# Expert retrieval with 24 row slots, eight of them in the weight ring, and the search for the next rows moved between the value rows of VectorE

**Trace summary.** How to read it: one execution, slowest core, us unless ns; L and a number is a source line. 1 busy time by engine, 2 the same in 40 slices (tenths; PEclk the granted TensorE clock), 3 DMA queues, 4 the chain that set the end, 5 groups by cost and what they waited for, 6 DMA issues and landing times.

```text
span 3383.9 us, 30582 instructions
## 1 busy us (share of the span) xinstructions
PE 2367.8 (70%) x9831; PEld 1541.1 (46%) x9831; DVE 1768.1 (52%) x3782; ACT 702.8 (21%) x1328; POOL 1118.7 (33%) x1103
## 2 busy tenths in 40 slices
PE   6997999989799899833455533389985554333555
PEld 3454778875598677621222211156765222111222
DVE  2343657663376221467565677522126656776654
ACT  1241334332233143110011110112601111100111
POOL 2000000000000000056666666730004666666675
PEclk9998999989799899966777766789998777667777
DMA  8251675632143522489999899953235999999997
GB/s 250 83 192 50 255 292 215 203 137 100 50 175 125 192 100 77 147 304 353 342 346 336 325 333 342 391 191 103 97 124 192 348 330 332 333 351 347 344 333 284
DMA packets 263140, 797.54 MB, mean 236 GB/s; under 512 B 20793, under 2 KB 23065, under 8 KB 262976
## 3 DMA queue, kind: packets, MB, share of 16 engines
q0 software_dynamic: 151264, 542.69, 43.9%
q1 hardware_dynamic: 110736, 250.62, 20.5%
q10 hardware_dynamic: 976, 2.22, 0.2%
HBM read 793.60 MB, written 1.84 MB: 235 GB/s over the span
## 4 chain that ended last, share of the span: by engine, by line
PE 56%; DVE 22%; POOL 7%; issue 7%; DMA 5%; DVEq 2%; ACT 1%; ACTq 0%; POOLq 0%
PE bank L585 24%; PE bank L1031 10%; PE bank L813 8%; POOL big L524 7%; DVE hT L1816 7%; PE bank L830 7%; DVE xn L1816 7%; DMA big<-in_expert_u,picks 2%; DVEq L1311 1%; DMA big<-in_expert_v,picks 1%; PE bank L605 1%; PE bank L726 1%; DMA ring<-in_w_ff 1%; DVE ring L1759 1%; DVE xn L1338 1%
## 5 line engine op out<-in xcount | busy, mean ns | idle before, releaser
L1031 PE MATMUL bank<-big,hT 128*128 128x512 f32 x1536 | 697.7, 617 | 857.4 <-ACT hT L1300 857.4
L1031 PEld LDWEIGHTS bank<-big,hT 128*128 128x128 f32 x1536 | 303.6, 199 | 1251.5 <-ACT hT L1300 878.9
L524 POOL DMA_INDIRECT big<-in_expert_u,picks x512 | 543.7, 1062 | 832.6 <-DVE picks L1803 617.4
L524 POOL DMA_INDIRECT big<-in_expert_v,picks x512 | 532.3, 1040 | 315.5 <-issue 147.6
L1848 DVE SCALAR_TENSOR_TENSOR xn<-big,dots,xn 128x1024 f32<-128x1024 f32 x128 | 165.2, 1290 | 486.1 <-DMA big<-in_expert_v,picks 481.6
L585 PE MATMUL bank<-hT,ring 128*128 128x256 f32 x1792 | 406.3, 385 | 6.9 <-ACT hT L1209 3.1
L585 PEld LDWEIGHTS bank<-hT,ring 128*128 128x128 f32 x1792 | 341.1, 193 | 54.1 <-issue 8.5
L1816 DVE CUSTOM_DVE_ANT_0 xn<-big,gate 128x1024 f32<-128x1024 f32 x256 | 313.8, 1226 | 83.9 <-DMA big<-in_expert_u,picks 53.9
L1816 DVE CUSTOM_DVE_ANT_0 hT<-big,gate 128x1024 f32<-128x1024 f32 x256 | 313.1, 1223 | 22.6 <-DMA big<-in_expert_u,picks 15.8
L1581 DVE TENSOR_TENSOR w_lo<-ring,w_hi 128x1024 fp32r<-128x1024 f32 x192 | 233.7, 1222 | 147.2 <-ACT w_hi L1201 145.9
L585 PE MATMUL bank<-ring,hT 128*128 128x512 f32 (+1 forms) x736 | 294.7, 560 | 8.0 <-DVE hT L1395 4.4
(11 more groups left out here) (257 smaller groups left out, 2710.2 us busy)
## 6 DMA issues: line engine op xcount, KB each, us to landing
ring<-in_w_ff SPq DMA_DIRECT2D x48, 2048.0 KB, 7.6
ring<-in_w_in SPq DMA_DIRECT2D x26, 2048.0 KB, 8.9
ring<-in_w_mod SPq DMA_DIRECT2D x24, 2048.0 KB, 11.6
ring<-in_w_out SPq DMA_DIRECT2D x8, 2048.0 KB, 7.7
ring<-in_w_query SPq DMA_DIRECT2D x8, 2048.0 KB, 11.3
big<-in_expert_u,picks POOLq DMA_INDIRECT x512, 6.3
big<-in_expert_v,picks POOLq DMA_INDIRECT x512, 6.2
ring<-in_w_diff_o SPq DMA_DIRECT2D x2, 2048.0 KB, 7.5
```

Of the source, the lines that this page charges most:

```text
L524: pool.indirect_dma_start(out=expert[s], out_offset=None, in_=tables[v], in_offset=bass.IndirectOffsetOnAxis(ap=picks[:, t, k:k + 1], axis=0),
L1031: last = nc.tensor.matmul(outs[half][:, :], diag[:, n, :], expert[j][:, half * CH:(half + 1) * CH], start=False, stop=False, skip_group_ch ...
```

**Starting point.**

| | us |
|---|---|
| median of 3 runs (lowest, highest) | 3376.49 (3376.47, 3379.39) |
| the profiled execution's own time | 3385.86 |
| its span in the trace | 3383.9 |
| retrieval of layer 0, first row issued to last product begun | 1422.2 to 2239.8 |
| retrieval of layer 1, the same | 2558.9 to 3362.7 |
| mean granted TensorE clock, share of full | 0.848 |

**Reference program.**

```python
def peer_ffn(h, w_query, sub_keys, expert_u, expert_v):
    q = (t @ w_query).reshape(T, PEER_HEADS, 2, PEER_HALF)
    s = jnp.einsum('thpd,pnd->thpn', q, sub_keys).astype(jnp.float32)
    top_s, top_i = lax.top_k(s, PEER_TOPK)
    cand_s = (top_s[:, :, 0, :, None] + top_s[:, :, 1, None, :]).reshape(T, PEER_HEADS, PEER_TOPK * PEER_TOPK)
    cand_i = (top_i[:, :, 0, :, None] * N_KEYS + top_i[:, :, 1, None, :]).reshape(T, PEER_HEADS, PEER_TOPK * PEER_TOPK)
    best_s, best_pos = lax.top_k(cand_s, PEER_TOPK)
    experts = jnp.take_along_axis(cand_i, best_pos, axis=-1).reshape(T, PEER_HEADS * PEER_TOPK)
    gates = jax.nn.softmax(best_s, axis=-1).reshape(T, PEER_HEADS * PEER_TOPK)
...
        act = jax.nn.gelu(jnp.einsum('td,ted->te', tb, expert_u[eb]).astype(jnp.float32), approximate=False)
        return jnp.einsum('te,ted->td', (gb * act).astype(tb.dtype), expert_v[eb])
```

**Change tried.**

1. The retrieval gets 24 slots: the 16 of `big` (their order turned by 4 instead of 8 places) and 8 lent by ring slots 0 and 1. Row g of the layer (0 to 511) uses slot g % 24 up to row 479, and the last 32 rows go round the 16 slots of `big` alone.
2. GpSimd waits in batches of 4 rows instead of 8, for the last reader of the slots of these four, and only where the number grew since the last wait. The wait for the scores moves from row 8 to row 12.
3. Chunk 0 of a layer now waits for a new semaphore, `lent_free`. GpSimd raises it after a drain, once before the layers (behind the bias and mask loads) and once at the end of each layer's issues. Chunks 1 to 3 stand behind chunk 0 in SP's queue.
4. The six pieces of the next stage's search all go behind the value rows of DVE (r = 3, 7, 11, 15, 19, 23); the calls behind the u rows and before `weighed` are gone.
5. Waits and slots of PE, ACT and DVE are numbered by row (`nth_use`, `freed_p`, `slot_of`) instead of by run; the arithmetic instructions and their order are otherwise the same.

```diff
-ROWS = 16
-HALF = ROWS // 2
+SLOTS_OWN, SLOTS_LENT = 16, 8
+ROWS = SLOTS_OWN + SLOTS_LENT
+BATCH = 4
...
-        expert = [big[:, (j + ROWS // 2) % ROWS * D:((j + ROWS // 2) % ROWS + 1) * D] for j in range(ROWS)]
+        expert = [big[:, (j + 4) % SLOTS_OWN * D:((j + 4) % SLOTS_OWN + 1) * D] for j in range(SLOTS_OWN)]
+        expert += [ring[:, j // 4, j % 4 * D:(j % 4 + 1) * D] for j in range(SLOTS_LENT)]
...
+        TOTAL, NP = 2 * LAT * PICKS, 12
+        LENT_UNTIL = TOTAL - 2 * SLOTS_OWN
+
+        slot_of = [g % ROWS if g < LENT_UNTIL else (g - LENT_UNTIL) % SLOTS_OWN for g in range(TOTAL)]
+        uses_of = [slot_of.count(s) for s in range(ROWS)]
+        nth_use = [slot_of[:g + 1].count(slot_of[g]) for g in range(TOTAL)]
+        by_pe = [g // SPAN % 2 == 1 and g % 4 != 3 for g in range(TOTAL)]
+        freed_p = [sum(by_pe[:g + 1]) for g in range(TOTAL)]
+        freed_v = [g + 1 - freed_p[g] for g in range(TOTAL)]
...
+        def row_before(g):
+
+            return max((o for o in range(g) if slot_of[o] == slot_of[g]), default=None)
...
                     sp.wait_ge(chunk_used, l * CHUNKS_B + CHUNKS_A + max(0, c - SLOTS + 1))
                     sp.nop(nofuse=True)
+                    if c == 0:
+                        sp.wait_ge(lent_free, l + 1)
+                        sp.nop(nofuse=True)
...
+            pool.drain().then_inc(lent_free, 1)
             with pool.Fori(0, LAYERS) as l:
...
+                    for value in range(2):
+                        for r in range(SPAN):
+                            g = row_number(stage, value, r)
+                            if g == SLOTS_OWN - 4:
+
+                                pool.wait_ge(emptied["sc"], me.at(8, "sc"))
                                 pool.nop(nofuse=True)
+                            if r % BATCH == 0 and row_before(g) is not None:
+                                last = max(row_before(h) for h in range(g, g + BATCH))
+                                if freed_v[last] > seen_v:
+                                    seen_v = freed_v[last]
+                                    pool.wait_ge(S["free_v"], me.at(seen_v, "free_v"))
+                                    pool.nop(nofuse=True)
+                                if freed_p[last] > seen_p:
+                                    seen_p = freed_p[last]
+                                    pool.wait_ge(S["free_p"], me.at(seen_p, "free_p"))
+                                    pool.nop(nofuse=True)
+                            k = c * SPAN + r
                             pool.indirect_dma_start(
...
+                pool.drain().then_inc(lent_free, 1)
...
-                        if j % 2:
+                        if r % 2:
                             flush()
-                        if r % 8 == 4:
-                            next(parts, None)
                     flush().then_inc(S["dotted"], 1)
...
                     v.tensor_tensor(gt, gt, spread(rr[:, 0:2], 2, 16), ALU.mult)
                     flush()
-                    next(parts, None)
...
+                    for r in range(SPAN):
+                        g = row_number(stage, 1, r)
+                        if by_pe[g]:
+                            continue
+                        dve.wait_ge(row_in[slot_of[g]], me.at(16 * nth_use[g], f"row_in{slot_of[g]}"))
+                        v.scalar_tensor_tensor(acc, expert[slot_of[g]], dots[:, t, c * SPAN + r:c * SPAN + r + 1], acc,
+                                               ALU.mult, ALU.add).then_inc(S["free_v"], 1)
+                        flush()
+                        next(parts, None)
```

More of the change, by code:

```diff
@@ L260, in build, with row_number @@
         row_in = [sem(f"row_in{i}") for i in range(ROWS)]
-        VROWS = [j for j in range(ROWS) if j % 4 == 3]
-        PROWS = [j for j in range(ROWS) if j % 4 != 3]
-        NV, NP, RUN = len(VROWS), len(PROWS), PICKS // ROWS
         STAGES = [(t, c) for t in range(LAT) for c in range(4)]
         NSTAGE, SPAN = len(STAGES), PICKS // 4
-        RUNS = SPAN // ROWS
-        BATCHES = 2 * SPAN // HALF
+        TOTAL, NP = 2 * LAT * PICKS, 12
[6 more added lines that the diff above has]
+        freed_v = [g + 1 - freed_p[g] for g in range(TOTAL)]
+        def row_number(stage, value, r):
+            return (2 * stage + value) * SPAN + r
+        def row_before(g):
+            return max((o for o in range(g) if slot_of[o] == slot_of[g]), default=None)
         PER = {"Bxn": 4, "ff_z": 1, "ff_e": 1, "c_ready": 1, "p_ready": 32, "w_ready": 8,
@@ L503, in _ @@
                 tables = [A[name].rearrange("l e n -> (l e) n") for name in ("expert_u_2", "expert_v_2")]
+                seen_v = seen_p = 0
                 for stage, (t, c) in enumerate(STAGES):
@@ L524, in _ @@
                             pool.indirect_dma_start(
-                                out=expert[s], out_offset=None, in_=tables[v],
+                                out=expert[slot_of[g]], out_offset=None, in_=tables[value],
                                 in_offset=bass.IndirectOffsetOnAxis(ap=picks[:, t, k:k + 1], axis=0),
-                            ).then_inc(row_in[s], 16)
+                            ).then_inc(row_in[slot_of[g]], 16)
+                pool.drain().then_inc(lent_free, 1)
@@ L1293, in _ @@
                     act.wait_ge(S["weighed"], me.at(stage + 1, "weighed"))
-                    for run in range(RUNS):
-                        turn = stage * RUNS + run
-                        for n, j in enumerate(PROWS):
-                            if turn:
-                                act.wait_ge(S["free_p"], me.at((turn - 1) * NP + n + 1, "free_p"))
-                            k = c * SPAN + run * ROWS + j
-                            nc.scalar.activation(diag[:, n, :], eye[:, :], ACT.Copy,
-                                                 scale=dots[:, t, k:k + 1]).then_inc(S["diag_ready"], 1)
+                    for r in range(SPAN):
+                        g = row_number(stage, 1, r)
+                        if not by_pe[g]:
+                            continue
+                        n = freed_p[g]
+                        if n > NP:
+                            act.wait_ge(S["free_p"], me.at(n - NP, "free_p"))
+                        nc.scalar.activation(diag[:, (n - 1) % NP, :], eye[:, :], ACT.Copy,
+                                             scale=dots[:, t, c * SPAN + r:c * SPAN + r + 1]).then_inc(S["diag_ready"], 1)
         @block.vector
@@ L1842, in _ @@
                     flush().then_inc(S["weighed"], 1)
-                    for run in range(RUNS):
-                        for j in VROWS:
-                            k = c * SPAN + run * ROWS + j
-                            dve.wait_ge(row_in[j], me.at(16 * (stage * 2 * RUNS + RUNS + run + 1), "row_in"))
-                            v.scalar_tensor_tensor(acc, expert[j], dots[:, t, k:k + 1], acc,
-                                                   ALU.mult, ALU.add).then_inc(S["free_v"], 1)
-                            flush()
-                            next(parts, None)
+                    for r in range(SPAN):
+                        g = row_number(stage, 1, r)
+                        if by_pe[g]:
+                            continue
+                        dve.wait_ge(row_in[slot_of[g]], me.at(16 * nth_use[g], f"row_in{slot_of[g]}"))
+                        v.scalar_tensor_tensor(acc, expert[slot_of[g]], dots[:, t, c * SPAN + r:c * SPAN + r + 1], acc,
+                                               ALU.mult, ALU.add).then_inc(S["free_v"], 1)
+                        flush()
+                        next(parts, None)
                     for _ in parts:
```

52 lines of the change are left out of this document (15 added, 37 removed).

**Forecast.** It took POOL's slot waits, 12.3 us a stage, as the bound. Layer gains of 82.4 and 68.6 us less 3 + 2 us for chunks make 146 us, off 3376.5: 3230 us; recorded range 3125 to 3290, own range 3184 to 3258.

**Effect.** New time over old: 0.937, so faster.

Median 3161.31 us of 4 runs (3158.45 to 3177.52), against 3377.94 us for the kernel before in the same session: ratio 0.937, 95% interval 0.934 to 0.940, 216.6 us less. The forecast was 3230 us, 146 us less. One run in what follows, 3211.4 us in e2, was slowed as a whole and is left out of that kernel's median.

What follows compares the result with a forecast made beforehand.

Steps and rivals of the forecast that it cites:

- What bounds the kernel now: In the retrievals, POOL's waits for slots held by DVE's dots and PE cost 12.3 us a stage, 196.6 us in all.
- 24 slots, batches of 4: POOL's slot waits: 29.4 us from issue to reading, no reader near it, so both kinds of wait go.
- Search pieces only between value rows: In DVE's v half: each piece fits before the next landing, picks have about 2 us slack, gain zero.
- Which pace: Issue pace of rows 12 to 511 in each layer: 1.40 us a row, making a stage 89.6 us.
- (c): Stage 7 of layer 1, without search, chunk loads or slot wait: 63 issues at 1.42 us each, 371 GB/s.
- (a): Behind chunk loads of stage 7, layer 0, queues are full: 20 issues at 1.27 us each, 409 GB/s, the transfer's own pace.
- Rival 1: In the retrievals the DMA queue stays full, pace 1.28 to 1.35 us a row, 3118 to 3184 us; chance 0.17.
- Rival 3: At POOL's wait for `picked`, picks come late: slower than before, about 3385 us if 13 us late; chance 0.05.
- Tail: From a layer's last u row issued (row 479) to its closing products: 52.8 us, stays.
- Four rows before the scores: At each layer's start, rows 8 to 11 go out inside the 18 us wait for ACT: four rows won.
- Chunk term at the first boundary: Chunk 0 of the first layer now waits for the mask load: 3 us of loss, bounds 0 and 8.
- the 2 us for the last five rows: At the end of layer 0, chunk loads slow the last five rows to about 2 us each: 2 us lost.

Runs made afterwards that it cites:

- e2: The changed kernel with 16 slots, none lent; batches of 4 and pieces behind value rows kept: 3174.6 us, median of three runs, ratio 0.937.
- e1: The changed kernel with the search pieces back behind u rows, before `weighed` and behind the first value row: 3161.0 us, ratio 0.936.
- e5: The changed kernel with 16 slots, none lent, and batches of 8; search pieces stay between value rows: 3202.2 us, ratio 0.947.
- e10: The changed kernel with batches of 8 and the search pieces back in the u half; 24 slots kept: 3213.5 us, ratio 0.951.
- e7: The changed kernel with every search piece one value row of DVE later: 3292.0 us, ratio 0.974.
- e9: The changed kernel with 16 slots, none lent, and the search pieces back in the u half; batches of 4 kept: 3295.1 us, ratio 0.977.
- e4: The changed kernel with the tokens copied to PSUM after stage 0 and read from there by the dot products: 3160.3 us, ratio 0.937.
- e3: The changed kernel with the first raise of `lent_free` moved ahead of the bias and mask loads: 3160.4 us, ratio 0.938.

**Why the forecast was 69 us too high.**

*What bounds the kernel now.* That slot waits of 12.3 us a stage stood between the kernel and its transfers was right. Where they came from was not seen. "With two batches of 8 in 16 slots, POOL can't go on before a whole batch is read" names slots and batches, which is half of it: e1 removes the waits by these alone. But e5 keeps both and has 24 us of the waits instead of 196.6. What made rows old was the lag of DVE at the end of the u half.

*24 slots, batches of 4.* Both kinds of wait went, as forecast, and at no price of the added waits. The reasoning gave a row 29.4 us to be read and found nobody near. True of the kernel after (worst row 13.8 us), but e1 and e10 show how near it would be with the pieces in the u half: 26.4 us.

*Search pieces only between value rows.* "Zero", because only the meetings of two-operand instructions with POOL were counted. This step failed in its reason: it is worth some 179 us without the other two parts (e5) and nothing beside them (e1). The number it put into the sum does stand. The price of the pieces was time of DVE, not of POOL: DVE has only 1.28 - 1.26 = 0.02 us a row to spare in the u half.

*Which pace.* This is the step that missed: 1.40 us a row was taken, 1.32 and 1.305 came from row 12 to row 479 (616.3 and 609.4 us), 467 x (0.080 + 0.095) = 82 us of the total. That "the issue itself" is late next was right; its price was not. With 0.97 us for an issue and 0.30 for the gap, 1.40 holds 0.13 us a row for held issues, and that is the term of the sum that was too large: measured are 58 us over 1024 rows, 0.06 us a row.

It followed stretch (c), stage 7 of layer 1, and one stretch was too little to go by. The same stage has no search, no chunk loads and no slot stall in the kernel after and in e2 either, with the same work for DVE. The windows of L537 for its 63 issues, with the columns of the earlier trace rows, first the kernel after, then e2:

```profile
3043.90:3125.12 81.22, 62.02 (x63) 0.75 1.02 403
```

```profile
3063.60:3151.80 88.20, 69.00 (x63) 0.73 0.98 369
```

That is 1.29 and 1.40 us a row, with 2.1 and 8.7 us above 0.97, where (c) had 1.42 and 9.9. So the pace of (c) does not belong to the stage. Whether POOL and DVE meet in mid-flight changes from stage to stage: in the kernel after the stages hold 1.1 to 10.1 us each.

What keeps them apart in most of its stages stays open. Calm in the u half isn't needed: e1 has its search pieces there, and DVE 11 us behind the landings, and yet the same 59 us above 0.97 and the same pace, 614.3 and 615.0 us from row 12 to 479. Gaps of POOL don't always bring holds either: with 14 gaps for picks e7's u rows take 1.13 to 1.15 us, near (c)'s 70.17 / 63 = 1.11, but e9 has 119 us of stalls and 59 us above 0.97. No run varied the phase alone.

*The Trainium skill's rule.* The Trainium skill, "SBUF — State Buffer", section "Who interferes with whom", was used as speaking against pace (a). The trace agrees with it in e4: a dot product with one operand in SBUF held no issue, one with two held it to its end. It got the wrong weight in the forecast: it says that the two contend, and I took the number of meetings as unchanged, while it fell from 139 to 45 of those with 0.4 to 1.0 us left.

*Rival 1.* Its time came, its mechanism only in part. The transfers run at 400 and 405 GB/s, near (a)'s 409, but POOL is within 0.03 us a row of them, and no long backlog stands behind it: a u row lands 6.5 us after its issue, against 6.3 before. It is a near tie between issue and transfer.

*Rival 3* named the right place, and gave it too much room and too small a price. The last piece ends 3.4 us after its value row began, and POOL starts 1.0 us after the picks, both as worked out. But at the faster pace the slack was not 2 us:

```profile
2623.34 1.28 DVE L1862 SCALAR_TENSOR_TENSOR xn<-ring,dots,xn 128x1024 f32<-128x1024 f32 x1 [2.11 <-DMA ring<-in_expert_v,picks]
...
2626.60 0.18 DVE L1819 CAST picks<-ring 128x32 uint32<-128x32 f32 x1
```

```profile
2628.26 0.94 POOL L537 DMA_INDIRECT big<-in_expert_u,picks  x1 [0.30 <-issue]
```

2628.26 - 2626.78 - 1.0 = 0.5 us. And in e7 a late pick cost twice its gap.

*The smaller terms.* Tail: 52.8 forecast, 52.9. Four rows before the scores: as forecast. Chunk term at the first boundary: 3 forecast, 7.3 came, the bound of 8 for a drain that waits for landings; e3 shows it. The chunk loads of stage 7 were misread in the earlier trace rows: the last of the 14 issues begins at the very end of the 26.50 us, so the pace there was 26.50 / 13 = 2.04 us a row, not 1.89; only the 2 us for the last five rows rest on it. These did not come, since SP issues chunk 0 only when the drain is over, 10.6 us after the last issue of layer 0. Checked on the spans: 119.8 + 112.9 - 6.6 - 0.4 = 225.7 against 225.5 us, where 6.6 is by how much later row 12 of layer 0 goes out than row 8 did (1457.33 - 1450.76), most of it the 7.3 of the first boundary, and 0.4 is what is lost between the layers, unassigned. Of the medians it is 216.6 us, the profiled run before having been 9 us above its median.

**What stays open.** Whether the lent slots are worth the last 13 us over 16 (e2 against after) is inside the scatter. e1's worst rows (28.5 us for the very worst) pass the allowed 26.9, and its waits never pass 1.1 us; it stands at the edge, and another layer shape may fall off it. Why POOL and DVE meet less in the changed kernel is open too.

**What to carry to other kernels.**

For a ring of buffers, compare two numbers before touching anything: how old a buffer is when it is read, at the worst place of a stage, and how many issues lie between its use and its reuse. The worst place can be on another engine, a phase after the delay arose. An engine whose work per item nearly equals the item interval can't absorb any extra work in that phase, and small pieces there add up; put them where the engine is idle per item. A gap ahead of a nearly saturated queue can cost more than itself: here 1.1 (e9) to 2 times (e7). And take a pace from several stretches of one kind, with their spread, not from one.

**What the runs showed of the hardware that was not expected.**

- An indirect DMA issue that begins beside a DVE instruction with two SBUF operands isn't slowed in proportion: it takes 0.40, 0.55, 0.79 us more (before) for 0.4 to 0.6, 0.6 to 0.8 and 0.8 to 1.0 us left, that is, it is held to the instruction's end; with up to 0.2 us left it costs nothing. If it begins less than 0.1 us after the instruction it is mostly not held (118 of 136 issues), from 0.1 to 0.3 us after it always is (198 of 198). With one of the operands in PSUM the hold is gone.
- The drain of GpSimd waited for the landing of the DMAs issued ahead of it, and some us more: it ended 2.5 us after the mask had landed. Behind the last row of layer 0 SP got its signal 2.6 us after the landing in all nine traces with lent slots, and 1.0 us after it in e2, e5 and e9, while the time since that row's issue went from 7.1 to 10.8 us.
- A gap of 5 us in the issues cost about 9.4 us a stage in e7, 131 / 14, half of it in the issues after the gap. The stalls of e9, 119 us, cost 134 us and no longer issues.
